# Routing and experts in one block, the first two pairs' rows by one-hot products

### What is the reference?

```python
D_MODEL, N_GROUPS, N_EXP_PER_GROUP, TOP_K_IN_GROUP, D_EXPERT = 1024, 4, 8, 2, 256     # 32 experts, fp32

def hier_moe(h, w_rg, b_rg, w_re, b_re, w_eg, w_eu, w_ed):        # h = rmsnorm(yp, g_moe)
    ...
    lg = (t @ w_rg).astype(F32) + b_rg.astype(F32)
    pg = jax.nn.softmax(lg, axis=-1)
    oh_g = jax.nn.one_hot(jnp.argmax(lg, axis=-1), N_GROUPS, dtype=F32)
    p_top = jnp.sum(pg * oh_g, axis=-1)
    le = jnp.einsum('td,gde->tge', t, w_re).astype(F32) + b_re.astype(F32)
    le_sel = jnp.einsum('tge,tg->te', le, oh_g)
    top_v, top_i = lax.top_k(le_sel, TOP_K_IN_GROUP)
    w2 = jax.nn.softmax(top_v, axis=-1) * p_top[:, None]
    in_group = jnp.sum(jax.nn.one_hot(top_i, N_EXP_PER_GROUP, dtype=F32) * w2[..., None], axis=1)
    gate = (oh_g[:, :, None] * in_group[:, None, :]).reshape(-1, N_EXPERTS)
    hid = jax.nn.silu(jnp.einsum('td,edf->tef', t, w_eg)) * jnp.einsum('td,edf->tef', t, w_eu)
    return jnp.einsum('tef,efd->td', hid * gate[..., None].astype(hid.dtype), w_ed)
```

### What does the change do?

`route` becomes a class `Route` whose parts run inside the block of `experts`; the barrier between the two goes. The gathers of pairs 0 and 1 and their transposes go. In their place, right after the ranks are known, VectorE builds the one-hot of pair 0's slots, scaled by each token's norm factor (`first_slots`, two 128x640 operations), and TensorE multiplies the token rows, which still lie in SBUF, by it: 2 banks x 4 chunks x 5 token tiles, 40 fp32 matmuls with 128 columns each (`select`). ScalarE stores the result with the gain, in eight 128x128 operations. Pair 1 gets the same after `gate_up(0)` and the index products. The weights of the two choices move behind the masks; the expert sums take five shifted additions in place of the 128x1024 product; the index products of token and output row become one. Twenty fp32r matmuls of zeros, 128x512, run on TensorE from the block's start. The second half of down 2 is asked for when VectorE has read the routing constants.

```diff
+    def gpsimd(self, pool):
+        m = self.m
+        pool.memset(self.still[:].bitcast(F32), 0.0).then_inc(self.still_set, 1)
...
+    def rank(self, pe):
+        ones, both, counts = self.ones, self.both, self.counts
+        pe.wait_ge(self.still_set, 1)
+        for _ in range(20):
+            pe.matmul(self.m.bank[0][:], self.still[:, 0:P], self.still[:], start=True, stop=True)
+        pe.wait_ge(self.tri_done, 1)
+        pe.wait_ge(self.mask_done, 1)
...
+    def look_up(self, pe):
+        pe.wait_ge(self.oh_done, 1)
+        for k in range(2):
+            for t in range(NT):
+                last = pe.matmul(self.index, self.sa[:, k, t, :], self.pb[:, k, t, :],
+                                 start=(k == 0 and t == 0), stop=(k == 1 and t == NT - 1), skip_group_check=True)
+        last.then_inc(self.ix_done, 1)
+
+    def select(self, pe, k, bank, done):
+
+        m = self.m
+        pe.wait_ge(self.first_done, k + 1)
+        for c in range(4):
+            for t in range(NT):
+                r = rows(t)
+                x = m.x[:r, t, :].rearrange("n (p c) -> n c p", c=C8)
+                last = pe.matmul(m.bank[bank][:, c * P:(c + 1) * P], x[:, 4 * bank + c, :], self.first[k][:r, t, :],
+                                 start=(t == 0), stop=(t == NT - 1), skip_group_check=True)
+        last.then_inc(done, 1)
...
+        def first_slots(k):
+
+            dve.tensor_tensor(self.first[k][:].rearrange("p t (e s) -> p t e s", e=2),
+                              across(across(C("iota")[:, 1:SLOT + 1], 1, 2), 1, NT),
+                              over(self.first_rank[:, :, 2 * k:2 * k + 2], SLOT), ALU.is_equal).then_inc(self.ch, 1)
+            link.n += 1
+            dve.wait_ge(self.ch, link.n)
+            dve.tensor_tensor(self.first[k][:], self.first[k][:], over(m.stat[:, 16:16 + NT], P), ALU.mult).then_inc(self.first_done, 1)
+
+        dve.wait_ge(self.rank_done, 1)
+        link(dve.scalar_tensor_tensor(self.first_rank[:], self.counts[:, 0:NT, 0:4], 1.0, both[:, 0:NT, 0:4].bitcast(F32),
+                                      ALU.add, ALU.mult))
+        first_slots(0)
...
+        first_slots(1)
...
+        dve.sem_inc(self.novp_done, 1)
+        dve.sem_inc(self.consts_read, 1)
+        dve.wait_ge(self.ix_done, 1)
...
@@ in experts
         @block.sync
         def _(sp):
-            n = count(sp)
+            R.sync(sp)
             pair_ids = lambda k: [slice(i, i + 1) for i in (2 * k, 2 * k + 1)]
-            B.load_down(sp, 2, pair_ids(2), B.down_in[2], (1,))
...
         @block.tensor
+            def select_rows(k):
                 for j in range(2):
                     if k:
-                        pe.wait_ge(xt_ev, 2 * k - 1 + j)
+                        stored(k - 1, j)
+                    R.select(pe, k, j, xt_done)
...
-            turn_rows(0)
+            R.rank(pe)
+            select_rows(0)
             gate_up(0)
-            turn_rows(1)
+            R.look_up(pe)
+            select_rows(1)
             for k in range(NPAIR):
                 if k < LAST:
                     gate_up(k + 1)
...
         @block.scalar
+            def first_rows(k):
+                for j in range(2):
+                    act.wait_ge(xt_done, 2 * k + 1 + j)
+                    for c in range(4):
+                        last = act.activation(B.xt[k][:, 4 * j + c, :], m.bank[j][:, c * P:(c + 1) * P], ACT.Copy,
+                                              scale=m.g_moe[:, 4 * j + c:4 * j + c + 1])
+                    last.then_inc(xt_first, 1)
```

More of the change, by code:

```diff
@@ L2156 @@
 for _n, _w in (("iota", P), ("pairs", NPW), ("key4", NG), ("key8", EPG), ("by64", 8), ("ids", NE), ("evens", NPT - 1),
-               ("ovs", OV), ("ovpairs", NOVP), ("valid", NT), ("token", NT), ("out_row", 2 * NT), ("dump", 1), ("before", NE * NE)):
+               ("ovs", OV), ("ovpairs", NOVP), ("valid", NT), ("token", NT), ("out_row", 2 * NT), ("dump", 1)):
     CONST[_n] = slice(_at, _at + _w)
@@ L2160 @@
 NCONST = _at
[L2163 to L2287, removed]
-            dve.wait_ge(m.rows_stored[0], 48)
-            dve.wait_ge(m.rows_stored[1], 32)
-            for k, o in enumerate((o1, o2)):
-                link(dve.tensor_tensor(mk[:, k].rearrange("p t (g e) -> p t g e", g=NG), over(og, EPG), across(o, 2, NG), ALU.mult))
-            dve.tensor_tensor(both[:, 0:NT], mk[:, 0], mk[:, 1], ALU.add).then_inc(mask_done, 1)
-            dve.wait_ge(rank_done, 1)
-            link(dve.tensor_copy(rk[:], m.bank[1][:, 0:NE * NT].rearrange("p (t e) -> p t e", t=NT)))
-            cnt, ov, ovb, ove = cv[0][:], cv[1][:], cv[2][:], cv[3][:]
-            link(dve.tensor_copy(cnt, m.bank[1][:, NE * NT:NE * (NT + 1)]))
-            b8 = big[:, 0:NE * 8].rearrange("p (e j) -> p e j", e=NE)
-            link(dve.tensor_tensor(b8, over(cnt, 8), across(C("by64"), 1, NE), ALU.is_gt))
-            link(dve.tensor_reduce(ov, b8, AX.X, ALU.add))
-            be = big[:].rearrange("p (e j) -> p e j", e=NE)
-            link(dve.tensor_tensor(be, across(ov, 1, NE), C("before").rearrange("p (e j) -> p e j", e=NE), ALU.mult))
-            link(dve.tensor_reduce(ovb, be, AX.X, ALU.add))
-            link(dve.tensor_tensor(ove, ovb, ov, ALU.add))
-            r, e, ob, q, tau, pair = (v2(k) for k in range(6))
-            each = lambda ap: across(across(ap, 1, NT), 1, 2)
-            for dst, other in ((r, across(rk[:], 1, 2)), (e, each(C("ids"))), (ob, each(ovb))):
-                link(dve.tensor_tensor(tmp[:], mk[:, 0:2], other, ALU.mult))
-                link(dve.tensor_reduce(dst, tmp[:], AX.X, ALU.add))
-            t8 = tmp[:, :, :, 0:8]
-            link(dve.tensor_tensor(t8, over(r, 8), each(C("by64")), ALU.is_ge))
-            link(dve.tensor_reduce(q, t8, AX.X, ALU.add))
-            link(dve.scalar_tensor_tensor(r, q, -float(SLOT), r, ALU.mult, ALU.add))
-            link(dve.tensor_tensor(ob, ob, q, ALU.add))
-            link(dve.scalar_tensor_tensor(ob, ob, NE - 1.0, e, ALU.add, ALU.subtract))
-            link(dve.tensor_scalar(q, q, 1.0, None, ALU.min))
-            link(dve.tensor_tensor(ob, ob, q, ALU.mult))
-            link(dve.tensor_tensor(tau, e, ob, ALU.add))
-            t24 = tmp[:, :, :, 0:NPT - 1]
-            link(dve.tensor_tensor(t24, over(tau, NPT - 1), each(C("evens")), ALU.is_ge))
-            link(dve.tensor_reduce(pair, t24, AX.X, ALU.add))
-            link(dve.scalar_tensor_tensor(tau, pair, -2.0, tau, ALU.mult, ALU.add))
-            link(dve.scalar_tensor_tensor(tau, tau, float(SLOT), r, ALU.mult, ALU.add))
-            dve.tensor_tensor(sa[:], each(C("iota")), over(tau, P), ALU.is_equal).then_inc(oh_done, 1)
-            link(dve.tensor_tensor(ph[:], each(C("pairs")), over(pair, NPW), ALU.is_equal))
-            dve.tensor_tensor(pbt[:], ph[:], across(over(C("token"), NPW), 1, 2), ALU.mult).then_inc(oh_done, 1)
-            dve.tensor_tensor(pbo[:], ph[:], over(C("out_row").rearrange("p (k t) -> p k t", k=2), NPW), ALU.mult).then_inc(oh_done, 1)
-            bo = big[0:1, 0:OV * NE].rearrange("p (j e) -> p j e", j=OV)
-            link(dve.tensor_tensor(bo, across(ove[0:1], 1, OV), over(C("ovs")[0:1], NE), ALU.is_le))
-            eo = big[0:1, 600:600 + OV]
-            link(dve.tensor_reduce(eo, bo, AX.X, ALU.add))
-            link(dve.tensor_scalar(eo, eo, NE - 1.0, None, ALU.min))
-            link(dve.tensor_copy(m.ovexp[0:1, 0:OV], eo))
-            np_ = big[0:1, 640:640 + NOVP]
-            link(dve.tensor_tensor(np_, ove[0:1, NE - 1:NE].to_broadcast([1, NOVP]), C("ovpairs")[0:1], ALU.is_gt))
-            link(dve.tensor_reduce(big[0:1, 660:661], np_, AX.X, ALU.add))
-            link(dve.tensor_copy(m.novp[0:1, 0:1], big[0:1, 660:661]))
-            dve.wait_ge(ix_done, 1)
-            at = m.bank[2][:, 0:NPT]
-            link(dve.tensor_scalar(spare[:], at, 0.0, 8192.0, ALU.is_equal, ALU.mult))
-            dve.scalar_tensor_tensor(m.idx[:], at, -1.0, spare[:], ALU.add, ALU.add).then_inc(indexed, 1)
-            dve.wait_ge(indexed, 1)
-            dve.wait_ge(ix_done, 2)
-            at = m.bank[3][:, 0:NPT]
-            link(dve.tensor_scalar(spare[:], at, 0.0, 8192.0, ALU.is_equal, ALU.mult))
-            link(dve.scalar_tensor_tensor(m.out_row[:], at, -1.0, spare[:], ALU.add, ALU.add))
@@ new lines, with __init__, v, sync @@
+class Route:
+    def __init__(self, nc, m, a):
+        self.m, self.a = m, a
+        low, turn, big, y1 = m.WH + 7664, m.WH + 4608, m.WH + 4864, m.Z + 8192
+        self.e4 = [m.at(f"route_e{k}", low + 40 * k, [NT, 8]) for k in range(6)]
+        self.ones = m.at("ones", low + 240, [P], F32R)
+        self.tri = m.at("earlier", low + 368, [P])
+        self.f = m.at("route_small", m.WH + 6464, [28, 8])
+        self.sums = [m.at(f"expert_sums{k}", turn + 64 * k, [2 * NE]) for k in range(2)]
+        self.first_rank = m.at("first_ranks", turn + 128, [NT, 4])
+        self.sa = m.at("slot_onehot", big, [2, NT, P], F32R)
```

(208 more changed lines are left out.)

### What did one profiled run look like?

One profiled execution on the slowest core, in us unless ns is written; L12 is line 12 of the kernel. 1 busy time (PEld: TensorE's weight loads), 2 busy tenths in 40 slices (PEclk: granted clock), 3 DMA queues, 4 the chain that ended last, 5 costly groups with the idle time before them and its releaser, 6 DMA issues. The chain is left out here.

```text
span 1054.8 us, 14333 instructions
## 1 busy us (share of the span) xinstructions
PE 880.2 (83%) x5710; PEld 623.6 (59%) x5710; DVE 525.9 (50%) x867; ACT 349.7 (33%) x636; POOL 134.7 (13%) x153
## 2 busy tenths in 40 slices
PE   8999999988887876999997788799349997878780
PEld 7888888876665555887786665588323442323230
DVE  5576458825656564546465464542643442223234
ACT  5434223425545544656443343433100110000010
POOL 2000027810000000006023000001011111111000
PEclk9999999999999997999999799899659998989895
DMA  8222042457787649124140364744657999999947
GB/s 279 80 81 80 1 121 98 190 170 264 301 285 274 240 143 367 39 75 166 56 170 15 125 235 162 231 188 190 275 189 311 422 419 420 421 420 422 420 172 277
DMA packets 73239, 231.86 MB, mean 220 GB/s; under 512 B 22353, under 2 KB 22993, under 8 KB 58705
## 3 DMA queue, kind: packets, MB, share of 16 engines
q1 hardware_dynamic: 64048, 220.33, 55.0%
q0 software_dynamic: 4608, 9.45, 2.4%
q10 hardware_dynamic: 4512, 1.12, 0.5%
HBM read 219.47 MB, written 18.74 MB: 226 GB/s over the span
## 5 line engine op out<-in xcount | busy, mean ns | idle before, releaser
L2438 PE MATMUL bank<-gate_up,slot_rows_t 128*64 128x512 f32 x512 | 128.7, 660 | 26.0 <-DMA gate_up<-w_exp_up 24.1
L2438 PEld LDWEIGHTS bank<-gate_up,slot_rows_t 128*64 128x64 f32 x512 | 42.5, 151 | 110.1 <-issue 78.0
L2643 DVE TENSOR_TENSOR slot_rows_t<-bank,g_moe 128x512 f32<-128x512 f32 x32 | 20.7, 686 | 150.6 <-PE bank L2432 150.6
L403 PE MATMUL bank<-in_wh,in_hth 128*128 128x512 f32 x224 | 89.0, 398 | 1.1 <-DVE in_htl L323 1.1
L405 PE MATMUL bank<-in_wh,in_htl 128*128 128x512 f32 x224 | 87.4, 390 | 0.0
L404 PE MATMUL bank<-in_wl,in_hth 128*128 128x512 f32 x224 | 87.3, 390 | 0.0
L1410 PE MATMUL bank<-mid_wh,mid_hth 128*128 128x512 f32 x160 | 63.7, 398 | 5.5 <-DVE mid_wl L1576 5.5
L2452 PE MATMUL bank<-down,hidden_t 128*64 128x512 f32 x256 | 58.5, 597 | 8.4 <-issue 7.3
L2596 ACT ACTIVATE swish<-bank 128x256 f32<-128x256 f32 x16 | 6.1, 384 | 176.7 <-PE bank L2438 176.7
L1411 PE MATMUL bank<-mid_wl,mid_hth 128*128 128x512 f32 x160 | 63.0, 394 | 0.0
L1413 PE MATMUL bank<-mid_wh,mid_htl 128*128 128x512 f32 x128 | 50.4, 394 | 0.0
(11 more groups left out here) (365 smaller groups left out, 1849.4 us busy)
## 6 DMA issues: line engine op xcount, KB each, us to landing
gate_up<-w_exp_gate SPq DMA_DIRECT2D x32, 1024.0 KB, 22.3
gate_up<-w_exp_up SPq DMA_DIRECT2D x32, 1024.0 KB, 24.9
down<-w_exp_down SPq DMA_DIRECT2D x32, 1024.0 KB, 23.1
in_w<-w_in SPq DMA_DIRECT2D x6, 2048.0 KB, 8.2
k_part<-cache_win_k SPq DMA_DIRECT2D x24, 512.0 KB, 5.3
v_part<-cache_win_v SPq DMA_DIRECT2D x24, 512.0 KB, 5.8
k_part<-cache_win_k SPq DMA_DIRECT2D x8, 1024.0 KB, 9.6
v_part<-cache_win_v SPq DMA_DIRECT2D x8, 1024.0 KB, 8.5
```

Source lines behind the costliest of these rows:

```text
L403: pe.matmul(o, hi, wh[b % 2][:, c, :], start=(c == 0), stop=False)
L2438: last = pe.matmul(bank[64 * h:64 * h + 64, :], B.xt[k % 2][:, c, 64 * h:64 * h + 64], B.gu[k % 3][h][:, :, c, :], start=(c == 0), stop=(c ...
```

### How fast was the old version?

| what | value |
|---|---|
| median of three runs | 1055.97 us |
| the profiled execution: its time, its span | 1056.65 us, 1054.8 us |
| first VectorE operation of `route` | at 747.70 us |
| masks of the chosen experts complete (`mask_done`) | at 756.75 us |
| VectorE from the last exponential to the masks | 754.67 to 756.75 us |
| one-hots of all slots, 128x1280, one VectorE operation | 1.49 us |
| expert sums by a 128x1024 product and reduction | 1.22 and 1.22 us |
| first transpose of pair 0's gathered rows | at 783.19 us |
| TensorE: nothing to do before the first rank product, before the first index product | 9.52 us, 12.85 us |
| share of the span: TensorE, VectorE, ScalarE | 83%, 50%, 33% |

### Did it help?

New time over old: 1.0152, so slower.

The kernel became slower: 1071.22 us (median of four, 1069.79 to 1072.22) against 1055.21 us for the kernel before, timed beside it. The ratio is 1.0152, 95% interval 1.0136 to 1.0168. The profiled execution took 1069.79 us, its span is 1068.0 us.

The account below looks back on a forecast made before the run. The end is set by the 420 GB/s weight stream's start and holes; gate and up 4 starting at 800.5 instead of 806 us gains 5.5 us, the rest keeping its length, giving 1050.5 us, range 1043 to 1058.

Parts of the forecast that it names:

- What bounds the kernel: End of the kernel: set by when the 420 GB/s stream of expert weights starts and by holes in it.
- the hole ahead of it: Weight stream before the change: 134 and 141 GB/s from 770 to 790 us, gate and up 3 waiting for gate_up(0).
- Select at 0.27 us a matmul, 10.8 us a pair: Selecting products of a pair: 40 fp32 matmuls at 0.27 us take 10.8 us, about 13 with half clock at first.
- The gain of 5.5 us from all else: Start of gate and up 4's load: 800.5 against 806 us, a gain of 5.5 us; rest of stream and tail unchanged.
- Pair 1 as the weak place: Index products 1.5, select 10.8, ScalarE 1.2, gate_up 7 us: gate_up(1) ends at about 800.5, only 4.5 us sooner.
- The halved clock as the way to the slower side: Zeros fail to hold the clock, both selects take about 20 us: gate_up(1) at 816, kernel 1066 us; slower chance 0.14.

### Why was the prediction wrong?

The cause of the slowdown is the layout of one operand. The products that pick the first two pairs' rows (a "select" is the 40 of one pair) load their 128x128 chunk of token rows at every eighth fp32 word. Such a load took 335 ns, and a select 23.3 to 24.0 us. With neighbouring words and nothing else altered, a load at full clock took 192 ns, the selects 15.2 and 11.9 us, and the kernel 1048.6 us, 0.4% below the kernel before (1053.1 us beside it) instead of 1.5% above it (1071.22 against 1055.21 us). That kernel leaves out the order of elements that the expert weights need, so it shows the cost and is no kernel to use. Part of the gain came by TensorE's clock, which came back to full with the faster loads: about 128 of the 160 records of the two selects ran at half clock in the change, 26 with neighbouring words.

- **What bounds the kernel: right.** The prediction said that the end is set by the stream of expert weights at 420 GB/s and by the hole ahead of it. After the change the stream has the same rate, 420 GB/s from 850 to 900 us, and the wait of its queue for the gate and up products grew from 12.4 to 32.4 us at the longest.
- **Select at 0.27 us a matmul, 10.8 us a pair: the step that failed.** The price was taken from a product of the same shape and type, 128x128 with 128 fp32 columns, in the retention stage. Its loaded operand lies in neighbouring words; that of the new products has a step of eight. Measured were 0.52 us a matmul at full clock (27 records in 7.0 us; an fp32 matmul leaves two) and 0.58 at half clock. Two selects on the path cost 47.2 us in place of the 24 or so of the sum (13 and 10.8). The sum had half clock for the first part of one select; it lasted for about 128 of the 160 records.
- **The gain of 5.5 us from all else: right in kind, near in size partly by luck.** With neighbouring words, the only term then altered, the kernel was 4.5 us faster than the kernel before (1048.6 against 1053.1, the interval of the ratio gives 1.3 to 6.3). Counted from the first VectorE operation of the routing, the first select began after 11.0 us, as forecast. The second gate and up product ended after 56.1 us, against 57.3 before and 52.8 forecast, mainly because the selects still took 27.1 us and not 24. The rest came mostly where the prediction said that lengths are kept: in the profiled executions it was 202.6 us from that product to the end of the last gate and up load, against 204.9 before (of these 2.3 us the forecast had counted 1), and 42.4 us from there to the end, against 44.9. In the profiles of the other changed kernels this tail was 42 to 44 us, so a part of it is chance.
- **Pair 1 as the weak place: right, and worse than forecast.** The prediction saw that the second select stands between two gate and up products and that the load of gate and up 4 (pair 4, counted from 0) waits for it. With 24.0 and 23.3 us for the selects the second gate and up product ended at 822.68 us, counted from the start of the routing 22.2 us later than before, although the first ended 3.0 us earlier.
- **The halved clock as the way to the slower side: it came about, but was only a part of the mechanism.** The prediction gave 1066 us if the zeros did not hold the clock and both selects ran at half of it, about 20 us each. The clock did fall, to 0.50 about 1.5 us into the first select, and stayed there for most of both. The price was near what neighbouring words cost at half clock, 0.26 us a record, 21 us a select. What the prediction missed is that a full clock would have helped little: with the step a record took 0.26 us at full clock too, against 0.29 at half. Only with neighbouring words and full clock together was it 0.144 us. With neighbouring words the clock also fell, 1.3 us into the first select, but came back about 8 us after that select began.
- **The zeros: no matter.** Without them the kernel took 1073.47 us, not to be told from 1071.22 us; with them the way from the first rank product to the first select was 0.4 us shorter, and the first select took 23.95 us against 23.96 without.

The trace of the kernel before had the warning. Transposes of the same `x` at every eighth word loaded in 188 ns, transposes of neighbouring words in 139 ns. The price of a select had to be taken from a line with its step; the recorded rows had none for a plain matmul, so the term should have had a wide range.

The edge is now known too. At full clock every second word loaded in 196 ns, nearly as fast as neighbouring words; every fourth in 329 ns, about as slow as every eighth. The Trainium skill's page "Advanced Engine Details and Errata", section "SBUF Cachelines", states that SBUF has lines of 16 bytes and that two hits on a line are needed for full speed. By that rule a step of two fp32 words is free and one of four is not, and the runs agree: 0.15 us a record with two words, 0.27 with four. The Trainium skill's page "SBUF — State Buffer", section "Door 1: The DMA port swizzle", gives the same rule and adds that fp32 can step by four for free; the run with every fourth word, 1071.66 us, says otherwise for a load of TensorE.

What stays open: what the step and the clock would each cost alone is worked out from paces, and no run held the clock fixed. Why the clock returned with loads of 192 and 196 ns and not with loads of 329 and 335 ns is not shown; the runs show only that within a select it did so in both kernels with the shorter loads and in none of the three with the longer loads. That the extra time is spent in fetching the loaded operand rests on the load records and on the step (with the order of elements that goes with it) being the only thing altered; the moving operand's step was not tried.

### What carries over to other kernels?

Take the price of a matmul from a line with the same layout of its loaded operand, not only the same shape and type: at 128 columns and full clock a step of eight fp32 words took a load from 192 to 335 ns and a record from 0.144 to 0.26 us. When a gather by DMA is replaced by products on the engine that a later stage waits for, sum what stands between the two products that release the next transfers, for each pair by itself; here the first came 3.0 us sooner and the second 22.2 us later. When a loop runs at half clock, compare its pace at both clocks within the trace before taking the clock for the cause, and compare again once the other cause is gone: here the clock was worth a tenth with loads of 335 ns and nearly a factor of two with neighbouring words.

### What did the runs show of the hardware?

At full clock an fp32 load of 128 columns took 192 ns from neighbouring words, 196 ns at every second, 329 ns at every fourth and 335 ns at every eighth word: an edge, not a slope. At half clock a load of neighbouring words took 333 ns, while one at every eighth word took 335 ns at full and 334 ns at half clock. So a load that the step has made slow loses nothing more by the halved clock, and a load at half clock is as slow as a stepped one. And a TensorE that the records show busy all the time (15.0 of 15.0 us) was granted half clock for most of both selects while its loads were slow; with fast loads the same products came back to full clock about 8 us after they began (neighbouring words) or 5 us (every second word) and kept it for the rest of that select and all of the next.
